# A mixture-of-experts inference step: gathered rows turned in quarters on VectorE, activated rows turned by ten products

## The edit

The rows are written to DRAM in quarters whose elements are permuted; a gather fetches, for 32 places at a time, four quarters on four groups of 32 partitions, in three indirect transfers of 128 pieces of 1 KB. VectorE's 32x32 block transpose turns them, and VectorE multiplies by the gains; there are two turned buffers. The index table has three times four shifted copies. The activated rows are turned by ten products with the identity in place of six transposes, and this step stands between gate and up. A partition of the down weights now takes two pairs of neighbouring rows. (The branch for more than 96 places is changed alike and is not shown.)

```diff
         XT = V8[:, 4, :].rearrange("p (k n) -> p k n", k=KC)
+        XQ = [a[:, 0:Q4 * 2 * P] for a in (V8[:, 4, :], V4[:, :])]
+        XTQ = [a.rearrange("p (q k n) -> p q k n", q=Q4, k=KC) for a in XQ]
...
+        XS4 = XS.rearrange("r (a f) -> (r a) f", a=4)
...
-            return A["w_down"][l, e].rearrange("(f p) n -> p f n", f=FC)
+            return A["w_down"][l, e].rearrange("(a p b) n -> p a (b n)", a=2, b=2)
...
                 def gather(e, j):
                     if isinstance(e, int):
-                        after(pool, sem("xt_tr"), e - 1 + l * NE)
+                        after(pool, sem("xg_read"), e - 1 + l * NE)
                         settled(pool)
-                        pool.indirect_dma_start(out=XG[j][0:CAP, :], out_offset=None, in_=XS,
-                                                in_offset=bass.IndirectOffsetOnAxis(ap=IDX[0:CAP, e:e + 1], axis=0))\
-                            .then_inc(sem(f"xg_in_{j}"), 16)
+                        for q in range(Q4):
+                            if e == 0:
+                                pool.wait_ge(sem("routed"), 5 + q + l * 8)
+                            pool.indirect_dma_start(out=XG[j][:, 2 * P * q:2 * P * q + 2 * P], out_offset=None, in_=XS4,
+                                                    in_offset=bass.IndirectOffsetOnAxis(ap=IDX[:, NE * q + e:NE * q + e + 1], axis=0))\
+                                .then_inc(sem("x0_in" if e + q == 0 else f"xg_in_{j}"), 16)
                         return
-                    after(pool, sem("xt_tr"), e - 1 + l * NE)
+                    after(pool, sem("xg_read"), e - 1 + l * NE)
                     settled(pool)
-                    pool.tensor_copy(idc[:, j:j + 1], IDX[:, bass.ds(e, 1)]).then_inc(sem("idc_ready"), 1)
+                    pool.tensor_copy(idc[:, Q4 * j:Q4 * j + Q4].rearrange("p (q e) -> p q e", e=1),
+                                     IDX[:, :].rearrange("p (q e) -> p q e", q=Q4)[:, :, bass.ds(e, 1)]).then_inc(sem("idc_ready"), 1)
                     pool.wait_ge(sem("idc_ready"), e - 1 + l * (NE - 2))
                     settled(pool)
-                    pool.indirect_dma_start(out=XG[j][0:CAP, :], out_offset=None, in_=XS,
-                                            in_offset=bass.IndirectOffsetOnAxis(ap=idc[0:CAP, j:j + 1], axis=0))\
-                        .then_inc(sem(f"xg_in_{j}"), 16)
+                    for q in range(Q4):
+                        pool.indirect_dma_start(out=XG[j][:, 2 * P * q:2 * P * q + 2 * P], out_offset=None, in_=XS4,
+                                                in_offset=bass.IndirectOffsetOnAxis(ap=idc[:, Q4 * j + q:Q4 * j + q + 1], axis=0))\
+                            .then_inc(sem(f"xg_in_{j}"), 16)
...
-                def x_tr(e, j):
-
-                    k = 8 * e + 16 - 8 * j
-                    pe.wait_ge(sem(f"xg_in_{j}"), k + l * (8 * NE))
-                    after(pe, sem("xt_ready"), e + l * NE)
-                    transposes(XG[j], 0, CAP, KC).then_inc(sem("xt_tr"), 1)
-
-                def product(bank, slot, count, name):
+                def product(bank, slot, count, name, j):
                     pe.wait_ge(sem(f"w_in_{slot}"), count + l * (8 * NE))
                     w = W[:, slot, :].rearrange("p (k n) -> p k n", k=KC)
                     for k in range(KC):
                         for q in range(Q4):
-                            x = XT[:, k, 32 * q:32 * q + 32]
+                            x = XTQ[j][:, q, k, :]
                             pe.matmul(PS[32 * q:32 * q + 32, bank, 0:WIDE], x, w[:, k, 0:WIDE], start=(k == 0),
                                       stop=(k == KC - 1), tile_position=(0, 32 * q), skip_group_check=True)
                         for q in range(Q4):
-                            x = XT[:, k, 32 * q:32 * q + 32]
+                            x = XTQ[j][:, q, k, :]
                             mm = pe.matmul(PS[CAP:P, bank, P * q:P * q + P], x, w[:, k, WIDE:FF], start=(k == 0 and q == 0),
                                            stop=(k == KC - 1), tile_position=(0, CAP), skip_group_check=True)
                     mm.then_inc(sem(f"{name}_done"), 1)
@@ -1113,12 +1112,17 @@
                     if isinstance(e, int) and e == 0:
                         pe.wait_ge(sem("onto_step"), 3 + l * 3)
                     after(pe, sem("ht_ready"), e + l * NE)
-                    for f in range(FC - 1):
-                        pe.transpose(PS[:, 4, f * CAP:(f + 1) * CAP], HH[0:CAP, f * P:(f + 1) * P], ident[0:CAP, 0:CAP])
-                    for q in range(Q4):
-                        at = (FC - 1) * CAP + 32 * q
-                        mm = pe.transpose(PS[:, 4, at:at + 32], HH[CAP:P, P * q:P * q + P], ident[CAP:P, CAP:P],
-                                          tile_position=(CAP, 0))
+                    pairs = HH.rearrange("p (n b) -> p b n", b=2)
+                    for b in range(2):
+                        pe.matmul(PS[:, 4, b * CAP:(b + 1) * CAP], pairs[0:CAP, b, 0:P], ident[0:CAP, 0:CAP], start=(b == 0), stop=True,
+                                  skip_group_check=True)
+                    for b in range(2):
+                        at = (2 + b) * CAP
+                        pe.matmul(PS[0:64, 4, at:at + CAP], pairs[0:CAP, b, P:P + 64], ident[0:CAP, 0:CAP], start=False, stop=True,
+                                  tile_position=(0, 0), skip_group_check=True)
+                        for q in range(Q4):
+                            mm = pe.matmul(PS[64:P, 4, at + 32 * q:at + 32 * q + 32], pairs[CAP:P, b, 64 * q:64 * q + 64], ident[CAP:P, CAP:P],
+                                           start=False, stop=True, tile_position=(CAP, 64), skip_group_check=True)
                     mm.then_inc(sem("ht_tr"), 1)
...
-                        product(2, 3 * j, count, "gate")
+                        product(2, 3 * j, count, "gate", j)
                     else:
-                        product(3, 3 * j + 1, count, "up")
+                        after(pe, sem("h_ready"), e + l * NE)
+                        product(3, 3 * j + 1, count, "up", j)
                 def expert(e, j):
                     first = isinstance(e, int) and e == 0
                     halves(e, j, 0)
-                    halves(e, j, 1)
                     if not first:
                         h_tr(e - 1)
-                    x_tr(e + 1, 1 - j)
+                    halves(e, j, 1)
                     if not first:
                         down(e - 1, 1 - j)
@@ -1181,7 +1185,6 @@
                             mm = pe.matmul(PS[0:CAP, 5 + n, :], HT96[:, f, :], w[:, f, 512 * n:512 * n + 512], start=(f == 0), stop=(f == FC - 1))
                     mm.then_inc(sem("down_done"), 1)
-                x_tr(0, 0)
...
+            def in_quarters(t, out):
+
+                r = ROWS[t]
+                return dve.tensor_scalar(out[0:r, :].rearrange("p (a k n) -> p a k n", a=4, k=KC),
+                                         H[0:r, t, :].rearrange("p (a n k) -> p a k n", a=4, k=KC), rs[0:r, t:t + 1], None, ALU.mult)
+
...
-                dve.tensor_copy(IDX[:, :], PS[:, 7, 2 * P:2 * P + NE]).then_inc(sem("routed"), 1)
+                table = IDX[:, :].rearrange("p (q e) -> p q e", q=Q4)
+                for q in range(Q4):
+                    for a in range(4):
+                        ins = dve.tensor_scalar(table[32 * a:32 * a + 32, q], PS[32 * q:32 * q + 32, 7, 2 * P:2 * P + NE], 4.0, float(a),
+                                                ALU.mult, ALU.add)
+                    ins.then_inc(sem("routed"), 1)
...
-                def xt(e):
-                    dve.wait_ge(sem("xt_tr"), e + 1 + l * NE)
-                    gained(XT, 0, l, CAP).then_inc(sem("xt_ready"), 1)
+                def xt_first():
+
+                    x = XQ[0].rearrange("p (q k n) -> p q k n", q=Q4, k=KC)
+                    g = gains[:, l, :].rearrange("p (k a) -> p k a", a=1).to_broadcast([P, KC, 32])
+                    for q in range(Q4):
+                        own = slice(2 * P * q, 2 * P * q + 2 * P)
+                        if q == 0:
+                            dve.wait_ge(sem("x0_in"), 16 + l * 16)
+                        else:
+                            dve.wait_ge(sem("xg_in_0"), 32 + l * (24 * NE - 16))
+                        then(dve.transpose(XQ[0][:, own], XG[0][:, own]))
+                        ins = dve.tensor_tensor(x[:, q], x[:, q], g, ALU.mult)
+                    ins.then_inc(sem("xt_ready"), 1)
+                    dve.sem_inc(sem("xg_read"), 1)
+
+                def xt(e, j):
+                    dve.wait_ge(sem(f"xg_in_{j}"), 24 * e + 32 - 8 * j + l * (24 * NE - 16 + 16 * j))
+                    after(dve, sem("up_done"), e - 1 + l * NE)
+                    dve.transpose(XQ[j], XG[j][:, 0:Q4 * 2 * P]).then_inc(sem("xg_read"), 1)
+                    dve.wait_ge(sem("xg_read"), e + 1 + l * NE)
+                    x = XQ[j].rearrange("p (q k n) -> p q k n", q=Q4, k=KC)
```

(61 more changed lines are left out.)

## What the kernel has to compute

```python
def hier_moe(x, norm_g, w_rg, w_re, w_gate, w_up, w_down):
    u = rms_norm(x, norm_g)
    ...
    h = jax.nn.silu(jnp.einsum('ntd,edf->ntef', u, w_gate)) * jnp.einsum('ntd,edf->ntef', u, w_up)
    h = h * dense_w[..., None].astype(h.dtype)
    return jnp.einsum('ntef,efd->ntd', h, w_down)
```

## Baseline

| what | value |
|---|---|
| time, median of 3 (lowest, highest) | 1395.42 us (1392.59, 1399.41) |
| the profiled execution: time, span | 1393.3 us, 1391.3 us |
| busy share: TensorE, VectorE, ScalarE, GpSimd | 92%, 37%, 22%, 12% |
| mean granted clock of TensorE | 0.949 |
| TensorE busy, 240 to 280 us (expert loop) | 40.00 us of 40, clock 1.00 |
| transfer engines' busy share, rate, same stretch | 1.02, 398 GB/s |
| VectorE busy, same stretch | 3.15 us of 40 |
| median landing of an up-weight load, 110 to 150 us | 11.4 us |
| one issue of an expert's gather on GpSimd (L857) | 924 ns |

### Its profile

The page is one execution under the profiler, slowest core; times in us unless marked ns, Lnnn a source line. Parts: engine busy times, 40 slices in busy tenths (PEclk is TensorE's granted clock), DMA queues, the critical chain, the costliest instruction groups (busy, mean ns, idle before and its releaser), DMA issues.

```text
span 1391.3 us, 36243 instructions
## 1 busy us (share of the span) xinstructions
PE 1283.8 (92%) x15268; PEld 975.2 (70%) x15268; DVE 516.1 (37%) x1323; ACT 308.4 (22%) x767; POOL 168.5 (12%) x202
## 2 busy tenths in 40 slices
PE   5979999999986999999999898999997899999996
PEld 5869999999634766667675454545445899999983
DVE  3640000000176545564647566663026200000005
ACT  2200011111142131314144453534101011111000
POOL 4110000010202021212122111210000000000003
PEclk9869999999997999999999899999987899999999
DMA  8959999999898879897979898984264699999976
GB/s 283 369 183 372 382 391 388 393 399 363 295 362 285 278 249 364 274 384 260 384 256 356 263 359 261 345 301 182 93 255 149 245 384 390 391 389 389 390 295 212
DMA packets 147222, 437.00 MB, mean 314 GB/s; under 512 B 20711, under 2 KB 51304, under 8 KB 138270
## 3 DMA queue, kind: packets, MB, share of 16 engines
q1 hardware_dynamic: 99494, 367.58, 71.2%
q10 hardware_dynamic: 37296, 38.09, 8.4%
q0 software_dynamic: 10320, 29.79, 6.7%
HBM read 406.32 MB, written 29.44 MB: 313 GB/s over the span
## 4 chain that ended last, share of the span: by engine, by line
PE 66%; issue 12%; DVE 8%; ACT 6%; DMA 4%; SPq 2%; ACTq 1%; POOL 1%; DVEq 0%; POOLq 0%
PE PS L1102 12%; PE PS L1106 12%; PE PS L1355 8%; PE PS L1134 6%; PE PS L1492 6%; PE PS L1139 6%; PE PS L1024 3%; PE PS L1395 3%; PE PS L1433 2%; DVE KV L2433 2%; PE PS L1456 1%; PE PS L1016 1%; DVE PS L2483 1%; ACT W L1968 1%; DMA KV<-in_cache_k 1%
## 5 line engine op out<-in xcount | busy, mean ns | idle before, releaser
L1106 PE MATMUL PS<-W,KV 128*32 128x128 f32 x3072 | 345.8, 275 | 0.0
L1102 PE MATMUL PS<-W,KV 128*32 128x384 f32 x3072 | 342.6, 492 | 3.2 <-DVE KV L2054 3.2
L1106 PEld LDWEIGHTS PS<-W,KV 128*32 128x32 f32 x3072 | 338.1, 111 | 2.2
L2294 DVE TENSOR_TENSOR KV<-KV,PS 128x384 f32<-128x384 f32 x32 | 17.7, 554 | 483.2 <-PE PS L1120 426.7
L1355 PE MATMUL PS<-W 128*128 128x256 f32 x768 | 178.8, 387 | 0.7 <-ACT KV L1764 0.7
L1355 PEld LDWEIGHTS PS<-W 128*128 128x128 f32 x768 | 144.6, 193 | 30.3 <-issue 7.9
L1134 PE MATMUL PS<-W,KV 128*32 128x384 f32 x1440 | 162.2, 488 | 0.0
L1139 PE MATMUL PS<-W,KV 128*32 128x256 f32 x960 | 162.2, 327 | 0.0
L2433 DVE STREAM_TRANSPOSE KV<-KV 128x1024 f32<-128x1024 f32 x128 | 155.5, 1229 | 7.3 <-DMA KV<-in_cache_k 7.2
L1102 PEld LDWEIGHTS PS<-W,KV 128*32 128x32 f32 x3072 | 150.9, 110 | 4.5 <-DVE KV L2054 4.1
L1139 PEld LDWEIGHTS PS<-W,KV 128*32 128x32 f32 x960 | 95.6, 109 | 14.4
(11 more groups left out here) (305 smaller groups left out, 1478.8 us busy)
## 6 DMA issues: line engine op xcount, KB each, us to landing
W<-in_w_gate SPq DMA_DIRECT2D x32, 2048.0 KB
W<-in_w_up SPq DMA_DIRECT2D x32, 2048.0 KB, 15.1
W<-in_w_down SPq DMA_DIRECT2D x32, 2048.0 KB, 13.3
KV<-in_cache_k SPq DMA_DIRECT2D x256, 256.0 KB, 5.5
W<-in_cache_v SPq DMA_DIRECT2D x128, 512.0 KB, 8.1
yd<-KV ACTq DMA_DIRECT2D x30, 288.0 KB, 7.6
W<-in_w_kvf SPq DMA_DIRECT2D x4, 2048.0 KB, 18.3
W<-in_w_kvf ACTq DMA_DIRECT2D x8, 1024.0 KB, 7.8
```

The costliest lines, as they stand in the source:

```text
L1102: pe.matmul(PS[32 * q:32 * q + 32, bank, 0:WIDE], x, w[:, k, 0:WIDE], start=(k == 0), stop=(k == KC - 1), tile_position=(0, 32 * q), skip_ ...
L1106: mm = pe.matmul(PS[CAP:P, bank, P * q:P * q + P], x, w[:, k, WIDE:FF], start=(k == 0 and q == 0), stop=(k == KC - 1), tile_position=(0, C ...
```

## Expected

TensorE was taken to bound the expert loop, the transfer queues as second limit. From 1395.4 us, minus 14 over 31 experts (0.46 us each), plus 4 for layer starts, gave about 1385 us, range 1373 to 1400.

## Timing with the edit

Slower: a run takes 0.74% more time than it did.

| | before | after |
|---|---|---|
| median of 9 runs (lowest, highest) | 1392.73 us (1386.49, 1399.41) | 1404.45 us (1397.68, 1411.52) |
| the profiled execution: time, span | 1393.3 us, 1391.3 us | 1404.45 us, 1402.6 us |
| mean granted clock of TensorE | 0.949 | 0.952 |

The ratio is 1.0074, 95% interval 1.005 to 1.0098: the change makes the kernel slower by 0.7%, 10 to 12 us, which is little but more than the scatter of the runs.

A forecast was written before the change was run, and what follows sets the result against it.

The forecast's parts named there:

- TensorE bounds the loop: Expert loop: the chain is TensorE alone, with the same step every 17.62 us.
- VectorE makes the other turn in time: Expert loop: VectorE, mostly idle, turns the gathered rows in time, which removes 1.06 us from TensorE.
- The ten products take 1.3 us: Turn of activated rows: ten fp32 products, run as twenty instructions, replace 0.40 + 0.30 us of transposes and take 1.3 us.
- four with 128 weight columns, 96 moving: Turn of activated rows: four instructions with a full 128-column weight load, at 0.106 us each, give 0.42 us.
- four with 64 weight columns, 96 moving: Turn of activated rows: four instructions of 64 columns take about 0.3 us.
- twelve on the 32-row tile: Turn of activated rows: twelve instructions of 32 columns take about 0.05 us each, the pace of the expert products.
- 4 us of late starts: Start of each layer: a later first expert product was charged at 2 us a layer, 4 in all.
- The start of each layer, 2 us more for three gathers and small writes: Before each layer's first product: three gathers, about 0.92 us of issue each, and twelve index writes cost 2 us a layer.
- The fear that the old transposes had warmed up the clock: Start of each layer: the 1.56 us of transposes at low clock go, but they also served as warm-up.
- The transfers, busy all the time, would fall behind faster but hold: Expert loop weight loads: second limit; lag grows about twice as fast but stays just inside a slot's about 29 us.
- A lag of 26 us: Expert loop weight loads: a shorter period and 1 KB gathers make the lag grow to some 26 us.
- The prediction's strongest rival: Turn takes 2 us, loop gains nothing, late starts and weight waits add up: about 1405 us; chance of slower 0.16.

The follow-up runs named there:

- six, pair loads: The kernel after with the six transposes back in the old column order, down weights still loaded in pairs of rows: 1366.88 us, ratio 0.9829.

## Afterwards

### Why the prediction was wrong

**Main cause.** Turning the activated rows by ten fp32 products takes 2.20 us of TensorE an expert, where six transposes took 0.70. TensorE is the limit of both expert loops, so this takes back more than the 1.06 us that the move of the other turn to VectorE frees: the step of an expert goes from 17.62 to 18.02 us, and the two loops lose 6.7 and 6.4 us. With the six transposes alone put back into the new kernel, the step was 16.52 us and the kernel took 1367.1 us; with the ten products alone added to the kernel before, the step was 19.13 us and it took 1453.4 us.

**TensorE bounds the loop: right.** In every kernel it is busy 40 of 40 us inside the loop, at steps from 16.52 to 19.13 us, and the steps differ by what the turns on TensorE take, to within 0.04 us.

**VectorE makes the other turn in time: right.** With the six transposes back, the loops are 16.6 and 17.5 us shorter than before, 34.1 in all, and 1.06 us times 32 is 33.9.

**The ten products take 1.3 us: wrong, the step that failed.** They took 2.20. All three terms were too low:

| instructions | estimated | measured |
|---|---|---|
| four with 128 weight columns, 96 moving | 0.42 us | 0.64 us |
| four with 64 weight columns, 96 moving | 0.3 us | 0.62 us |
| twelve on the 32-row tile | 0.6 us | 0.94 us |

The price of the wide ones came from sixteen instructions of 16 moving columns at 0.106 us each, and was scaled by the width of the weights. But in the turn an instruction with 96 moving columns takes 0.16 us with 128 weight columns and 0.155 with 64: the width was the wrong thing to scale by. The price of the narrow ones, 0.05 us, came from the expert products, where four tiles of the array work side by side on long streams; the chain of waits shows 0.078 us each here, six in a row on one tile.

Part of this is the form. With the four wide pieces issued as transposes and all else kept, the turn took 1.66 us, so their form as products is worth 0.54 us. The other 0.96 us against the old 0.70 is the cut into more and narrower pieces, whose wide ones read every other element; which part is the count and which the stride is not shown.

With 2.20 in place of 1.3 the prediction's sum gives 14 us lost in place of 14 gained, and with its 4 us of late starts about 1413 us. The stretches as measured give 1392.7 + 2.2 + 6.7 - 2.9 + 6.4 - 1.1 = 1404.0. The difference is a base that was 2.7 us lower in the later runs, and an attention part and an end that took less.

On the weights, the Trainium skill ("TensorE: Matmul & The Clock Gate", LDWEIGHTS) says that the time of a weight load goes by its columns, about columns / 1.2 in ns. By it a load of 128 columns is estimated at 107 ns and one of 64 at 53 ns. The sixteen instructions of 128 weight columns at 0.106 us each agree. In the turn a load and its product together took 0.16 and 0.155 us, so there the width of the load did not set the pace.

On the form, the Trainium skill ("TensorE: Matmul & The Clock Gate", Terms) calls the transpose mode four times faster for fp32. Here the four wide pieces took 1.26 us as products and 0.72 us as transposes, 1.75 times faster; for pieces of this size the measured figure decides.

**The start of each layer, 2 us more for three gathers and small writes: right in size, wrong in place.** The first product of layer 0 starts 2.2 us later; the four kernels with the new start had it at 89.5, 90.1, 90.4 and 91.5 us, the two with the old one at 88.2. The three gathers are not what costs: from the last routing products (77.74 before, 79.80 after) to the first expert product the chain has 10.49 and 10.59 us. The delay stands ahead of them, where VectorE writes the rows in quarters: each block took about 0.4 us more, the last 1.15 us in place of 0.74. In the second layer the same start lies inside the attention stretch, where TensorE is idle for 69.6 to 70.6 us with the new start and 66.9 to 67.2 with the old. The fear that the old transposes had warmed up the clock did not come true: in the two loops the lower clock cost 1.5 and 2.1 us after, and 2.0 and 2.9 before.

**The transfers, busy all the time, would fall behind faster but hold: right in the outcome, wrong in the direction.** A lag of 26 us was forecast; loads landed after 9.3 to 11.6 us, and up weights, which had taken 17.4 us late in the layer before, after 9.3. It was not the longer step that saved them: with the four wide pieces as transposes the step was 17.48 us, below the 17.62 of before, the gathers were the new ones, and up weights landed after 9.3 us too. So the change, with its gathers in 1 KB pieces, did not make the lag grow; which part of it made the lag smaller was not tried. Even the step of 16.52 us, with landings of 14.8 us, had no wait for weights, and it took the same time with the down loads in either form.

**The prediction's strongest rival** had the narrow products at about 0.1 us, the turn at 2 us, late starts and waits for weights, and 1405 us. Its mechanism came, a turn that eats the gain. That its time fits to 1 us is in part luck: the narrow instructions took 0.078 us and the wide ones more than it had, the loops lost 13 us where it had nothing, and there was no wait for weights.

**The attention between the layers, which the change doesn't touch,** took from 710.7 to 719.7 us. The traces say by what. In windows of half a microsecond, the table sums TensorE's idle time, and its busy time times what the granted clock lacked of 1.00; the last row is what is left (us):

| from last down product to first gate product | before | after | six transposes | six, pair loads | four as transposes | products alone |
|---|---|---|---|---|---|---|
| length | 714.6 | 711.7 | 719.4 | 719.7 | 713.8 | 710.7 |
| TensorE idle | 66.9 | 69.6 | 70.6 | 69.9 | 70.4 | 67.2 |
| lost to the lower clock | 41.3 | 36.4 | 42.1 | 43.9 | 37.1 | 36.8 |
| the rest | 606.3 | 605.7 | 606.7 | 605.9 | 606.3 | 606.8 |

The rest is the same work in every kernel. The later start shows in the idle time, and nearly all else is clock. The largest single place lies near the end of the attention. The same 126 instructions took 21.85 us with the six transposes back, at half clock from about 938 to 954 us, and 16.86 us in the new kernel, first line and second:

```profile
937.48:959.33 21.85, 21.14 (x126) 13.98 (x127) 6.27 (x28) 11.20 (x36) 0.00 (x0) 0.62 0.23 84
958.92:975.78 16.86, 15.19 (x126) 10.61 (x127) 6.18 (x28) 11.21 (x36) 0.00 (x0) 0.90 0.30 111
```

So the 2.9 us that the attention gave back in the new kernel are mostly 4.9 us of clock, less 2.7 of idle time. Nothing shows them to be a merit of the change: thirteen runs of the kernel before went from 1384.7 us at a mean granted clock of 0.955 to 1402.1 us at 0.943. Why the clock stays at half for longer in one kernel than in another is open.

### What to carry to other kernels

Price a small fp32 product from rows with the same moving columns and the same neighbours on the array: neither a stream that fills four tiles at once nor a product of 16 columns told what 96 columns or a lone 32-row tile cost here. In a loop that TensorE bounds, turn by transposes where you can: a product with the identity ran as two instructions where a transpose ran as one. Judge the parts of a mixed change each by its own term: here the turn on VectorE was worth 34 us in the two loops, and the ten products cost 47. Where a stretch that the edit doesn't touch changes its length, look at its idle time and its granted clock before looking for a cause in the edit.

### What the runs showed of the hardware that was not expected

The transfers' busy share was no measure of what was left. In stretches of 40 us of the loop it was 1.02 at 398 GB/s before, and 1.02 at 423 GB/s with the six transposes put back in the new kernel, without a wait for weights.

TensorE's clock fell in places where TensorE had hardly paused. In the kernel after, TensorE paused 0.69 us ahead of the last turn of layer 0 (from the end of the products at 373.64 to 374.33). The clock fell at about 376.4, during the turn, and the last down product then ran at half clock, 1.2 GHz, for a while. The view by stretches:

```profile
370.00:374.00 4.00, 3.62 (x67) 3.35 (x58) 0.28 (x1) 0.49 (x1) 0.00 (x0) 1.00 1.06 393
374.00:378.00 4.00, 3.09 (x21) 2.30 (x22) 0.62 (x6) 0.49 (x1) 0.78 (x1) 0.79 0.40 148
378.00:382.00 4.00, 4.00 (x6) 1.40 (x5) 0.00 (x0) 0.00 (x0) 2.91 (x4) 0.50 0.59 152
```

The kernel before paused as long in the same place, 0.70 us ahead of the turn and 0.58 ahead of the down product, and its clock stayed at full, 2.4 GHz. Its last turn and its last down product:

```profile
366.00:368.50 2.50, 1.22 (x14) 0.72 (x9) 0.91 (x6) 0.49 (x1) 0.00 (x0) 1.00 1.05 404
370.00:376.00 6.00, 5.49 (x13) 1.79 (x11) 0.63 (x1) 0.47 (x1) 4.67 (x5) 1.00 0.59 168
```

So the pause alone does not tell whether the clock falls. The starts of the last down product's instructions span 9.4 us after and 6.5 before, and in layer 1 8.2 and 6.5. With the ten products alone on the kernel before, the clock fell inside the loop itself (mean 0.91 and 0.92 in two of six stretches, 0.50 from 174 to 177 us), with TensorE busy all the time; the lower clock cost 21 us in the two loops, against 5 before.
